# Two-layer encoder trunk: layers unrolled, the boundary between them interleaved

### Which function is being tuned?

```python
for l in range(2):
    h = rms_norm(x, mix_norm[l])                  # normalise
    proj = h @ w_in[l]                            # 1024 -> 7424 columns
    merged = sigmoid(gate_a) * (attention @ w_branch_a[l]) + sigmoid(gate_b) * (retention @ w_branch_b[l])
    x = x + merged @ w_out[l]
    h = rms_norm(x, ffn_norm[l])
    # router: best group, its two best experts, weights w1, w2, slots dest1, dest2
    y[slot] = expert(h[token of slot])            # blocks of 64 rows, 64 blocks here
    x = x + w1 * y[dest1] + w2 * y[dest2]         # adding ("combine")
```

### What does the change do?

The loop over `l` is written out, so every instruction stands once for each layer and waits against constants. The gathered rows go to `mix` (where the last expert's gate and up weights lie) for all four row tiles, and GpSimd no longer waits for `xt_done` between row tiles 1 and 2. The adding moves into a helper, `combine`, that the next layer calls: row tiles 0 and 1 ahead of its plan, 2 and 3 ahead of the normalising of row tiles 1 and 2; ScalarE's squares follow that order. In the second layer the first three weight parts are split ahead of everything, on ScalarE and on VectorE. The write of `hT_low` no longer waits for its own completion: it raises `free[b]` itself, and the first projection tile waits for the four banks instead of `hT_v`. It waits for the output store of its own row tile (`out_st[t]`), in the second layer alone. The diff:

```diff
--- before.py
+++ after.py
@@ -179,6 +179,8 @@
 
 
 TASKS = split_plan()
+FIRST_PARTS = [j for j, task in enumerate(TASKS) if task[0] == 0]
+assert FIRST_PARTS == [0, 1, 2]
 
 BRA, GB_0 = (next(n for n, (k, _, _) in enumerate(PLAN) if k == kind) for kind in ("bra", "gb"))
 INPUT_AT = {BRA - 5: (0, [0]), BRA - 4: (0, [1, 2]), BRA - 3: (0, [3, 4]), BRA - 2: (0, [5, 6]), BRA - 1: (0, [7])}
@@ -194,7 +196,7 @@
     return (ch + 1) // 2
 
 
-DVE_LINKS = 277
+DVE_LINKS = 269
 CHUNK_END = [max(n for n, (_, _, c) in enumerate(PLAN) if c == i) + 1 for i in range(NCH)]
 
 
@@ -271,8 +273,7 @@
 
         def gathered(t, k):
 
-            rows = (merged, hT)[t // 2][:, 4 * (t % 2) + 2 * k:4 * (t % 2) + 2 * k + 2, :]
-            return rows.rearrange("p a t -> p (a t)")
+            return mix[:, t // 2, 1024 * (2 * (t % 2) + k):1024 * (2 * (t % 2) + k + 1)]
 
 
 
@@ -454,7 +455,7 @@
                     dst, src = slots[s], src.rearrange("a b (q k) n -> q (a b k n)", q=P)
                 sp.dma_start(dst, src).then_inc(w_arr[s], 16)
 
-            with sp.Fori(0, DEPTH) as l:
+            for l in range(DEPTH):
 
 
                 sp.dma_start(gains[:, 0, :], mix_norm[bass.ds(l, 1), :].to_broadcast([P, D])).then_inc(gain_in, 16)
@@ -550,7 +551,7 @@
             pl.wait_ge(zero_out, 16 * (MAXBLK * BLK // P - 1))
             pl.wait_ge(y_out, 16)
             pl.sem_inc(zeroed, 1)
-            with pl.Fori(0, DEPTH) as l:
+            for l in range(DEPTH):
                 def W(s, per, c):
                     pl.wait_ge(s, l * per + c)
 
@@ -578,9 +579,6 @@
                 pl.wait_ge(y_out, c * 32 + 16)
                 pl.sem_inc(passed_pl, 1)
                 for t in range(NT):
-                    if t == 2:
-                        pl.wait_ge(xt_done, c + (l + 1))
-                        pl.sem_inc(passed_pl, 1)
                     for k in range(2):
                         pl.indirect_dma_start(gathered(t, k), None, ybuf,
                                               bass.IndirectOffsetOnAxis(ap=dest[:, k, t:t + 1], axis=0))\
@@ -608,7 +606,7 @@
             prep = pe.alloc_register("pe_prepared")
             pe.reg_mov(cnt, 0)
             pe.reg_mov(prep, 0)
-            with pe.Fori(0, DEPTH) as l:
+            for l in range(DEPTH):
                 def W(s, per, c):
                     pe.wait_ge(s, l * per + c)
 
@@ -713,7 +711,7 @@
                 def router_logits(t):
 
                     W(hT_a, 12, 8 + t + 1)
-                    W(hT_v, 12, 8 + t + 1)
+                    W(hT_v, NT, t + 1)
                     if t == 0:
                         W(gain2_in, 48, 48)
                     for k in range(KD):
@@ -753,7 +751,8 @@
                     if kind not in MOVING:
                         W(lo_done, len(TASKS), max(j for j, task in enumerate(TASKS) if task[2] <= n) + 1)
                     if kind == "ak" and i == 0:
-                        W(hT_v, 12, 8)
+                        for nb_ in range(NB_PJ):
+                            W(free[nb_], BANK_USES[nb_], 3)
                     col = (i % 4) * P
                     for k in range(KD):
                         first, last = (k == 0), (k == KD - 1)
@@ -894,7 +893,7 @@
             prep = ac.alloc_register("ac_prepared")
             ac.reg_mov(cnt, 0)
             ac.reg_mov(prep, 0)
-            with ac.Fori(0, DEPTH) as l:
+            for l in range(DEPTH):
                 def W(s, per, c):
                     ac.wait_ge(s, l * per + c)
 
@@ -921,7 +920,7 @@
 
                 def split_high(n, end):
                     for j, (c, q, _, at, at_end, last) in enumerate(TASKS):
-                        if (at, at_end) != (n, end):
+                        if (-1 if l > 0 and j in FIRST_PARTS else at, at_end) != (n, end):
                             continue
                         if c == 0:
                             W(kv_arr, 80, 80)
@@ -935,7 +934,8 @@
                         w, _, hi = split_part(c, q)
                         ac.activation(hi, w, ACT.Copy).then_inc(hi_done, 1)
 
-                for t in range(NT):
+                split_high(-1, False)
+                for t in range(NT if l == 0 else 2):
                     W(x_ready, NT, t + 1)
                     squares(0, t)
                 for n, (kind, i, ch) in enumerate(PLAN):
@@ -944,6 +944,9 @@
                     if kind == "wo" and i >= 4:
                         W(x_done, 8, i + 1)
                         squares(1, i - 4)
+                    if l > 0 and kind == "norm" and i in (2, 4):
+                        W(x_ready, NT, 1 + i // 2 + 1)
+                        squares(0, 1 + i // 2)
                     if kind == "norm":
                         W(full, NTILE, n + 1)
                         k0, t = 4 * (i % 2), i // 2
@@ -1093,7 +1096,17 @@
             prep = dv.alloc_register("dv_prepared")
             dv.reg_mov(cnt, 0)
             dv.reg_mov(prep, 0)
-            with dv.Fori(0, DEPTH) as l:
+
+            def combine(of, t):
+
+                dv.wait_ge(y_in[t], of * 32 + 32)
+                for k in range(2):
+                    dv.scalar_tensor_tensor(out=X[:, t, :], in0=gathered(t, k), scalar=w12[:, k, t:t + 1], in1=X[:, t, :],
+                                            op0=ALU.mult, op1=ALU.add).then_inc(cmb, 1)
+                    dv.wait_ge(cmb, of * 2 * NT + 2 * t + k + 1)
+                dv.sem_inc(x_ready, 1)
+
+            for l in range(DEPTH):
                 n_link = [0]
 
                 def W(s, per, c):
@@ -1157,34 +1170,39 @@
 
                 def split_low(n, end):
                     for j, (c, q, _, at, at_end, _) in enumerate(TASKS):
-                        if (at, at_end) == (n, end):
+                        if (-1 if l > 0 and j in FIRST_PARTS else at, at_end) == (n, end):
                             W(hi_done, len(TASKS), j + 1)
                             w, w_r, hi = split_part(c, q)
                             dv.tensor_tensor(w_r, w, hi.bitcast(F32), ALU.subtract).then_inc(lo_done, 1)
 
+                if l > 0:
+                    split_low(-1, False)
+                    combine(l - 1, 0)
+                    combine(l - 1, 1)
                 for n, (kind, i, ch) in enumerate(PLAN):
                     b = BANK_OF[n]
                     ps = bank[b]
                     if kind == "norm" and i == 0:
                         normalise(0, 0)
+                    if l > 0 and kind == "norm" and i in (0, 2):
+                        combine(l - 1, 2 + i // 2)
                     if kind == "norm" and i % 2 == 0 and i // 2 + 1 < NT:
                         normalise(0, i // 2 + 1)
                     if kind == "norm":
 
                         k0, t = 4 * (i % 2), i // 2
-                        if i % 2 == 0:
-                            W(saved, NT, t + 1)
+                        if i % 2 == 0 and l > 0:
+                            dv.wait_ge(out_st[t], 16 * l)
                         W(ss_done, 2 * NT, t + 1)
                         W(hT_a, 12, i + 1)
-                        link(dv.tensor_tensor(hT_low[:, t, k0:k0 + 4, :], ps[:, :].rearrange("p (k t) -> p k t", t=P),
-                                              hT_r[:, k0:k0 + 4, t * P:(t + 1) * P].bitcast(F32), ALU.subtract))
-                        dv.sem_inc(hT_v, 1)
-                        dv.sem_inc(free[b], 1)
+                        dv.tensor_tensor(hT_low[:, t, k0:k0 + 4, :], ps[:, :].rearrange("p (k t) -> p k t", t=P),
+                                         hT_r[:, k0:k0 + 4, t * P:(t + 1) * P].bitcast(F32), ALU.subtract)\
+                            .then_inc(free[b], 1)
                     if kind == "norm2" and i % 2 == 0:
                         W(full, NTILE, n + 1)
                         dv.tensor_copy(hT[:, 0:4, (i // 2) * P:(i // 2 + 1) * P],
                                        ps[:, :].rearrange("p (k t) -> p k t", t=P)).then_inc(hT_v, 1)
-                        W(hT_v, 12, 8 + i // 2 + 1)
+                        W(hT_v, NT, i // 2 + 1)
                         dv.sem_inc(free[b], 1)
                     if kind == "av":
                         dv.wait_ge(rel_out, 16)
@@ -1392,14 +1410,9 @@
                         dv.reg_add(cnt, cnt, 1)
 
 
-                for t in range(NT):
-                    W(y_in[t], 32, 32)
-                    for k in range(2):
-                        dv.scalar_tensor_tensor(out=X[:, t, :], in0=gathered(t, k), scalar=w12[:, k, t:t + 1], in1=X[:, t, :],
-                                                op0=ALU.mult, op1=ALU.add).then_inc(cmb, 1)
-                        W(cmb, 2 * NT, 2 * t + k + 1)
-                    dv.sem_inc(x_ready, 1)
                 assert n_link[0] == DVE_LINKS, n_link[0]
+            for t in range(NT):
+                combine(DEPTH - 1, t)
 
 
 def small_rel(ST):
```

### What does the profiler show before the change?

How to read it: one execution, slowest core, us unless ns; L and a number is a source line. 1 busy time by engine, 2 the same in 40 slices (tenths; PEclk the granted TensorE clock), 3 DMA queues, 4 the chain that set the end, 5 groups by cost and what they waited for, 6 DMA issues and landing times. The chain is left out here.

```text
span 2279.8 us, 31717 instructions
## 1 busy us (share of the span) xinstructions
PE 2119.6 (93%) x10294; PEld 1222.1 (54%) x10295; DVE 890.6 (39%) x1822; ACT 698.2 (31%) x1189; POOL 109.7 (5%) x195
## 2 busy tenths in 40 slices
PE   6999999999899999999579999999997999999993
PEld 4677677788633333333157776777885333333331
DVE  4685575435511111111247754844454111111112
ACT  3346644232211111111234476431322111111110
POOL 3000000000000000000200000000000000000002
PEclk9999999999899999999879999999998999999997
DMA  8622122225489999999912221221343999999995
GB/s 279 267 75 75 38 75 74 74 94 199 163 346 423 424 422 422 423 422 422 329 47 74 75 75 48 76 99 48 137 182 131 418 425 422 422 424 422 422 424 185
DMA packets 121678, 547.44 MB, mean 240 GB/s; under 512 B 16288, under 2 KB 18528, under 8 KB 105040
## 3 DMA queue, kind: packets, MB, share of 16 engines
q1 hardware_dynamic: 107168, 497.06, 54.3%
q0 software_dynamic: 14176, 49.09, 5.8%
q10 hardware_dynamic: 240, 0.09, 0.0%
HBM read 511.87 MB, written 36.44 MB: 241 GB/s over the span
## 5 line engine op out<-in xcount | busy, mean ns | idle before, releaser
L784 PE MATMUL bank<-hT_r,ring_r 128*128 128x512 f32 x1632 | 535.0, 401 | 13.8 <-DVE ring_r L1163 7.7
L784 PEld LDWEIGHTS bank<-hT_r,ring_r 128*128 128x128 f32 x1632 | 310.4, 190 | 96.2 <-DVE ring_r L1163 20.3
L784 PE MATMUL bank<-X_r,ring_r 128*128 128x512 f32 x816 | 321.6, 394 | 0.0
L1163 DVE TENSOR_TENSOR ring_r<-ring,ring_r 128x1024 fp32r<-128x1024 f32 x166 | 202.3, 1225 | 143.8 <-ACT ring_r L936 136.9
L1388 DVE TENSOR_TENSOR hT<-hT,bank 128x256 f32<-128x256 f32 x64 | 27.0, 422 | 569.7 <-ACT hT L1074 569.7
L829 PE MATMUL bank<-hn,PT 128*64 128x512 f32 x1056 | 242.3, 601 | 4.4 <-DVE PT L1352 4.4
L861 PE MATMUL bank<-ring,hT 128*64 128x512 f32 x1024 | 225.3, 592 | 2.1 <-DVE hT L1362 2.1
L861 PE MATMUL bank<-mix,hT 128*64 128x512 f32 x1024 | 225.2, 592 | 0.0
L936 ACT ACTIVATE ring_r<-ring 128x1024 fp32r<-128x1024 f32 x166 | 173.1, 1052 | 56.5 <-PE bank L784 35.0
L784 PEld LDWEIGHTS bank<-X_r,ring_r 128*128 128x128 f32 x816 | 155.2, 190 | 33.7 <-issue 3.4
L829 PEld LDWEIGHTS bank<-hn,PT 128*64 128x64 f32 x1056 | 77.2, 139 | 157.2 <-issue 157.2
(11 more groups left out here) (192 smaller groups left out, 2348.4 us busy)
## 6 DMA issues: line engine op xcount, KB each, us to landing
mix<-in_w_up SPq DMA_DIRECT2D x32, 2048.0 KB, 17.3
mix<-in_w_gate SPq DMA_DIRECT2D x32, 2048.0 KB, 12.6
ring<-in_w_up SPq DMA_DIRECT2D x32, 2048.0 KB, 16.9
ring<-in_w_gate SPq DMA_DIRECT2D x32, 2048.0 KB, 11.8
ring<-in_w_down SPq DMA_DIRECT2D x32, 2048.0 KB, 14.3
mix<-in_w_down SPq DMA_DIRECT2D x32, 2048.0 KB, 15.1
ring<-in_w_in SPq DMA_DIRECT2D x28, 2048.0 KB, 7.8
results_by_slot<-hT POOLq DMA_DIRECT2D x128, 128.0 KB, 6.3
```

The source lines that it names most:

```text
L784: ins = pe.matmul(ps[:, :], stationary, moving, start=first and j == 0, stop=last and j == 2)
L1163: dv.tensor_tensor(w_r, w, hi.bitcast(F32), ALU.subtract).then_inc(lo_done, 1)
```

### How long did it take before?

| quantity | value |
|---|---|
| time, median of 3 runs | 2282.27 us |
| lowest to highest | 2281.89 to 2282.36 us |
| the profiled execution's own time | 2281.62 us |
| its span | 2279.8 us |
| mean granted TensorE clock | 0.976 |
| TensorE busy (PE) | 2119.6 us, 93% |
| VectorE busy (DVE) | 890.6 us, 39% |
| ScalarE busy (ACT) | 698.2 us, 31% |
| instructions | 31717 |

### What was predicted before the run?

The prediction took VectorE as the bound at the layer boundary. It summed 5.5 us there, 1.2 us in the first layer and 1.5 us from constants to 8.2 us saved, giving 2274.0 us, range 2269.0 to 2278.5.

### Faster or slower?

The kernel needs nearly the same time, 0.44% less.

The changed kernel takes 2274.34 us (median of 7 executions, 2274.03 to 2275.96). The kernel before, run beside it, takes 2282.97 us (median of 7, 2281.89 to 2292.9). The ratio is 0.9956 with a 95% interval of 0.9941 to 0.9971. The profiled execution took 2274.03 us, its span is 2272.4 us, 7.4 us shorter than before.

The account below looks back on a forecast made before the run.

Parts of the forecast that it names:

- VectorE bounds the boundary: At the layer boundary VectorE's own chain, from its first addition at 1127.47 us, sets when the next projection starts.
- The idle time at the loop's end goes: At the layer boundary, the 3.22 us that VectorE idles at the loop's end disappear.
- The additions are only moved, worth nothing: At the layer boundary, VectorE does the additions either way, so moving them gains nothing.
- The start of the additions stays at 1127.47 us: VectorE's first addition at the boundary hangs on the last block's store and the gather, left in order, so 1127.47 stays.
- The boundary's term: The second layer's first projection starts near 1152.4 us instead of 1157.93, 5.5 us earlier.
- The last step: At the boundary, turning, copying and splitting the last row tile takes some 3.7 us after its normalising ends.
- The first layer's term: Ahead of the first layer's first projection at 28.45 us, the gaps behind the writes vanish: about 1.2 us.
- Constants in place of computed wait values: Wake-ups elsewhere in the kernel get shorter by some 1.5 us, a guess.
- The feared stalls of a longer instruction stream: Written-out second layer fetches instructions; stalls like the 3.22 us one, four or five times, give about 2287 us.

### Why was the prediction nearly right?

The prediction was 2274.0 us, 8.2 us less than the 2282.27 us that the kernel before had then. Measured were 2274.34 us, 7.9 us less than that and 8.6 us less than the kernel before run beside it; the spans of the two traces differ by 7.4 us. The main cause is that VectorE's own chain bounds the layer boundary, and the change took pieces out of it: from the first addition of gathered rows to the next layer's first projection matmul it was 30.46 us before and 23.82 us after, which is 6.64 of the 7.4 us. Moving the additions is not the cause.

- **VectorE bounds the boundary: held.** With one part at a time undone its chain grew by 0.72 us (additions first), 1.15 us (weight splits late) and 1.25 us (completion waits back), and with all three undone by 2.82 us. With the old kernel's loop alone written out it shrank by 3.26 us, from 29.35 to 26.09 us. The steps add up: 3.26 us for the loop's end, 0.50 us for the rest of the change (a dropped semaphore above all, which was not tried alone) and 2.82 us for the three parts make 6.58 us. The chain leaves out the wait for the second row tile's rows.
- **The idle time at the loop's end goes: held.** Of the 3.22 us ahead of the first reciprocal 0.14 us are left with the written-out loop and nothing else, and the whole kernel took 2278.89 us, against 2284.61 us for the kernel before beside it. This is the largest single piece, about half of the gain. The Trainium skill, "Runtime: NRT & Kernel Launch", Instruction fetch mechanics, says that a taken branch out of the fetched window stalls the engine until its target is fetched; the gap that went agrees with it in place, but no run here separates the fetch from the branch itself.
- **The additions are only moved, worth nothing: nearly.** Interleaving them hides the turn through TensorE and ScalarE for the first row tile: 0.42 us of waiting and a slower first pair of writes, 0.72 us in all. The sum had zero for it.
- **The start of the additions stays at 1127.47 us: held** but for the 0.77 us that the first layer gained.
- **The boundary's term was mis-sized: 5.5 us forecast, 6.64 us measured.** What was mis-sized is the length of VectorE's chain: the stretch to the end of the last normalising was put at 21.2 us and took 20.2. The sum laid durations end to end, but a row's duration overlaps the next instruction's start: a write of 0.69 us is followed by the next after 0.60, and a reciprocal with its multiply takes 1.4 us, not 1.6. The last step, 3.7 us for turning, copying and splitting the last row tile, measured 3.66 us.
- **The first layer's term failed: 1.2 us forecast from the gaps behind the writes, 0.52 us measured, and not from them.** With the loop alone written out and every gap still there, the first projection began at 27.91 us, with the whole change at 27.93 us; with the completion waits put back it began at 27.77 and 27.51 us. Closing the gaps won nothing here. VectorE reached the last normalising 1.6 us earlier (20.49 against 22.10 us), but ScalarE then waited 1.24 us for the first weights to land, VectorE idled for its copy of them, and VectorE's split of them stood ahead of its last write. ScalarE's timeline of the changed kernel, and in the last two lines VectorE's:

```profile
24.87 1.06 ACT L935 ACTIVATE ring_r<-ring 128x1024 fp32r<-128x1024 f32 x1 [1.24 <-DMA ring<-in_w_in]
25.84 0.58 ACT L953 ACTIVATE hT_r<-bank 128x512 fp32r<-128x512 f32 x1
25.96 1.23 DVE L1176 TENSOR_TENSOR ring_r<-ring,ring_r 128x1024 fp32r<-128x1024 f32 x1 [1.53 <-ACT ring_r L935]
27.10 0.69 DVE L1198 TENSOR_TENSOR X_r<-bank,hT_r 128x512 fp32r<-128x512 f32 x1
```

- **Constants in place of computed wait values: 1.5 us guessed, at most about 0.6 us measured, and the cause not shown.** From the first projection of a layer to its last expert matmuls the first layer took 0.25 us less and the second 0.38 us less. With the loop alone written out, which brings the constants, the first took 0.20 us more and the second 0.79 us less. Such differences are no larger than the scatter between traces, and the mean granted clock was 0.977 against 0.976. At the end 0.4 us came back: the last stretch grew from 38.36 to 38.76 us, mostly as the second row tile's gathered rows came with 1.44 us of waiting, not 0.84.
- **The feared stalls of a longer instruction stream did not come.** The second layer, all new code, was 0.38 us faster, not slower.

Two terms were too large by 0.7 and 0.9 us, one was too small by 1.1 us, and the last stretch, which the sum left out, took 0.4 us more. That the total came so near is in part luck.

### What carries over to other kernels?

When one engine's own work bounds a stretch, ask of every part of a change what it removes from that engine: here taking out an idle loop end (3.3 us), a split that could be done while waiting for data (1.15 us) and completion waits that nobody needed (1.25 us) paid, and reordering the rest paid 0.7 us. A price that one place shows need not hold at another: the same gaps, closed ahead of the first layer's first projection, won nothing, as that waited for weights to land. In such a sum use the distance from one start to the next, read from a merged row of the same instruction, rather than durations; and where a gap closes at the start of a kernel, look for the transfer that lands next, because here it took over as the bound.

### What did the runs show of the hardware?

- A hardware loop over a long body cost VectorE 3.22 us of idle time where it jumped back, on the path; written out, 0.14 us stood there.
- On VectorE the next write of 128x512 started 0.60 us after the last one without a wait, 0.91 us after it with a wait for its own completion and one semaphore raised apart, and 1.01 us with a second one raised. The Trainium skill, "VectorE: DVE Perf Modes", The DRAIN you can't avoid, reports that a semaphore after each operation costs nothing extra. No run here leaves the semaphore out, so that is not shown; what costs 0.31 us here is to wait for it as well and to raise another apart.
- One and the same kernel (the change with the completion waits back) took 2273.40 to 2280.41 us in ten executions on one chip, at mean granted clocks of 0.972 to 0.977. That is more than any part tried here is worth, while its chain at the boundary came out at 24.02 and 24.04 us in two traces.
- Behind the same 2.5 us of TensorE's idle time in the first layer the granted clock fell to 0.50 in three of eight traces and stayed at 1.00 in five. From the first layer's first projection to the router's counting matmuls it was 589.06 us in a trace with this fall, with a second one at 352 us and with the lower clock in the first 3 us, and 586.33 us in one without them.
